# A two-layer streaming encoder: the prompt's latent attention forms its values once a head, and each step turns first and multiplies its weight tiles last

## The edit

The values of a head are multiplied once, after its four query blocks, instead of once a step. The turned weights of a head are collected for all 512 queries (`mla_eT`, and `mla_eM` for the meta keys, two places each), so that a key tile is one matmul over all queries that see it: 5 matmuls a head with 128 to 512 columns in place of 14 with 128. The columns in all stay the same, 1792 a head. The result is copied out once a head. The order of a step on TensorE was scores, late tiles, values of the step before, turning; it becomes scores, turning, at every fourth step the values of the head before, late tiles. Queries and values are read where they lie, and the copies on GpSimd are gone, with their semaphores.

```diff
-        mla_eT, = run(names["ukT"][0], ("mla_eT", [P, 2, QT + 1, P]))
-        mla_vs, = run(names["mla_eT"][1], ("mla_vs", [P, 2, QT + 1, VB]))
-        assert names["mla_vs"][1] <= names["ukT"][1]
-        mla_qs, = run(names["uk"][0], ("mla_qs", [P, 2, SEQ]))
+        mla_eT, = run(names["o_lat"][0], ("mla_eT", [P, 2, QT, SEQ]))
+        assert names["mla_eT"][1] <= names["ukT"][1]
+        mla_eM, = run(names["uk"][0], ("mla_eM", [META, 2, SEQ]))
 ...
-        def mla_scores(u):
-
-            return ps[:, 0:3, :].rearrange("p b n -> p (b n)")[:, 512 * (u % 2):512 * (u % 2) + PM]
-
-        def mla_out(u):
-
-            return (ps[:, 3, 0:P], ps[:, 2, 256:256 + P])[u % 2]
+        def mla_scores(g):
+
+            return ps[:, 0:3, :].rearrange("p b n -> p (b n)")[:, 512 * (g % 2):512 * (g % 2) + PM]
+
+        def mla_out(h):
+
+            return ps[VB * (h % 2):VB * (h % 2 + 1), 3, 0:SEQ]
 ...
             def mla_prompt(l):
                 a = att["mla"]
-
-                def scores(i2, u, first=False):
-                    hh, i = divmod(u, QT)
+                rows = slice(0, NOPE + ROPE)
+
+                def scores(g, first=False):
+                    h, i = divmod(g, QT)
                     n = META + P * (i + 1)
-                    step = l * H * QT + i2 * 2 * QT + u
-                    if i == 0:
-                        e.wait_ge(a["qs"], l * H + i2 * 2 + hh + 1)
-                    e.wait_ge(a["max"], l * H * QT if first else step - 1)
-                    if i == QT - 1 and i2 * 2 + hh:
-                        e.wait_ge(a["out_done"], step - 3)
-                    e.sem_inc(past_wait, 1)
-                    rows = slice(0, NOPE + ROPE)
-                    for c, (lo, hi) in enumerate(((0, min(n, 512)), (512, n))):
+                    e.wait_ge(a["max"], l * H * QT if first else l * H * QT + g - 1)
+                    e.sem_inc(past_wait, 1)
+                    q = qbT[rows, h, META + P * i:META + P * (i + 1)]
+                    for lo, hi in ((0, min(n, 512)), (512, n)):
                         if lo < hi:
-                            last = mm(mla_scores(u)[:, lo:hi], mla_qs[rows, hh, P * i:P * (i + 1)],
-                                      one(kbT[rows, ds(i2 * 2 + hh, 1), lo:hi]), start=True, stop=True)
+                            last = mm(mla_scores(g)[:, lo:hi], q, kbT[rows, h, lo:hi], start=True, stop=True)
                     last.then_inc(a["scores"], 1)
 
-                def turn(i2, u):
-                    i = u % QT
-                    step = l * H * QT + i2 * 2 * QT + u
-                    e.wait_ge(a["p"], step + 1)
-                    e.wait_ge(a["pT"], step)
-                    e.sem_inc(past_wait, 1)
-                    p = ms[:, u % 2]
+                def turn(g):
+                    i = g % QT
+                    e.wait_ge(a["p"], l * H * QT + g + 1)
+                    e.wait_ge(a["pT"], l * H * QT + g)
+                    e.sem_inc(past_wait, 1)
+                    p = ms[:, g % 2]
                     mm(tpt[0][0:META, 0, :], p[:, 0:META], ident, is_transpose=True, start=True, stop=True)
                     for k in range(i + 1):
                         last = mm(tpt[0][:, 1 + k, :], p[:, META + P * k:META + P * (k + 1)], ident, is_transpose=True, start=True, stop=True)
                     last.then_inc(a["turned"], 1)
 
-                def values(i2, u):
-                    hh, i = divmod(u, QT)
-                    step = l * H * QT + i2 * 2 * QT + u
-                    if i == 0:
-                        e.wait_ge(a["vs"], l * H + i2 * 2 + hh + 1)
-                    e.wait_ge(a["pT"], step + 1)
-                    e.wait_ge(a["out_done"], step - 1 if u else step)
-                    if u % QT == 1:
-                        e.wait_ge(a["max"], step + 3)
-                    e.sem_inc(past_wait, 1)
-                    out = mla_out(u)[VB * hh:VB * (hh + 1)]
-                    mm(out, mla_vs[0:META, hh, 0, :], mla_eT[0:META, u % 2, 0, :], start=True, stop=False)
-                    for k in range(i + 1):
-                        last = mm(out, mla_vs[:, hh, 1 + k, :], mla_eT[:, u % 2, 1 + k, :], start=False, stop=(k == i))
+                def values(h):
+                    e.wait_ge(a["pT"], l * H * QT + (h + 1) * QT)
+                    e.wait_ge(a["out_done"], l * H + max(h - 1, 0))
+                    e.sem_inc(past_wait, 1)
+                    v = slice(h * VB, (h + 1) * VB)
+                    mm(mla_out(h), vb_meta[0:META, v], mla_eM[:, h % 2, :], start=True, stop=False)
+                    for k in reversed(range(QT)):
+                        last = mm(mla_out(h)[:, P * k:SEQ], vb_tok[:, k, v], mla_eT[:, h % 2, k, P * k:SEQ], start=False, stop=(k == 0))
                     last.then_inc(a["out"], 1)
 
-                def late_part(i2, u):
+                def late_part(g):
+                    i2, u = divmod(g, 2 * QT)
                     b = B_LATE + i2
                     slot = b % 2
                     k0, k1 = late_units(u)
@@ -740,24 +728,18 @@
                     if k1 == KD:
                         last.then_inc(block_done[slot], 1)
 
-                def two_heads(i2, final):
-                    for u in range(2 * QT):
-                        then = step_after(i2, u, 2, final)
-                        if then and u:
-                            scores(*then)
-                        late_part(i2, u)
-                        if u:
-                            values(i2, u - 1)
-                        turn(i2, u)
-
-                    if not final:
-                        scores(*step_after(i2, 2 * QT - 1, 3, final))
-                    values(i2, 2 * QT - 1)
-
-                for u in range(3):
-                    scores(0, u, first=u < 2)
-                for i2 in range(H // 2):
-                    two_heads(i2, i2 == H // 2 - 1)
+                e.wait_ge(qb_done, l * H + H)
+                e.sem_inc(past_wait, 1)
+                for g in range(3):
+                    scores(g, first=g < 2)
+                for g in range(H * QT):
+                    if 0 < g < H * QT - 2:
+                        scores(g + 2)
+                    turn(g)
+                    if g and g % QT == 0:
+                        values(g // QT - 1)
+                    late_part(g)
+                values(H - 1)
 ...
-                def transposed(i2, u):
-                    i = u % QT
-                    e.wait_ge(a["turned"], l * H * QT + i2 * 2 * QT + u + 1)
-                    e.sem_inc(past_wait, 1)
-                    act(mla_eT[0:META, u % 2, 0, :], tpt[0][0:META, 0, :], ACT.Copy)
-                    act(mla_eT[:, u % 2, 1:2 + i, :], tpt[0][:, 1:2 + i, :], ACT.Copy).then_inc(a["pT"], 1)
+                def transposed(g):
+                    h, i = divmod(g, QT)
+                    cols = slice(P * i, P * (i + 1))
+                    e.wait_ge(a["turned"], l * H * QT + g + 1)
+                    e.sem_inc(past_wait, 1)
+                    act(mla_eM[:, h % 2, cols], tpt[0][0:META, 0, :], ACT.Copy)
+                    act(mla_eT[:, h % 2, 0:i + 1, cols], tpt[0][:, 1:2 + i, :], ACT.Copy).then_inc(a["pT"], 1)
 ...
+                for g in range(2):
+                    exps(g)
+                for g in range(H * QT):
+                    i2, u = divmod(g, 2 * QT)
+                    transposed(g)
+                    if g + 2 < H * QT:
+                        exps(g + 2)
+                    if u == 0 and i2:
+                        late_gate_out(i2 - 1)
+                    if u == 2:
+                        split(l, B_LATE + i2 + 1)
 ...
-                def outputs(i2, u):
-                    hh, i = divmod(u, QT)
-                    e.wait_ge(a["out"], l * H * QT + i2 * 2 * QT + u + 1)
-                    e.sem_inc(past_wait, 1)
-                    rows = slice(VB * hh, VB * (hh + 1))
-                    copy(one(obT[rows, ds(i2, 1), i * P:(i + 1) * P]), mla_out(u)[rows]).then_inc(a["out_done"], 1)
+                def outputs(h):
+                    e.wait_ge(a["out"], l * H + h + 1)
+                    e.sem_inc(past_wait, 1)
+                    copy(obT[VB * (h % 2):VB * (h % 2 + 1), h // 2, :], mla_out(h)).then_inc(a["out_done"], 1)
 ...
+                for g in range(H * QT):
+                    i2, u = divmod(g, 2 * QT)
+                    if g + 1 < H * QT:
+                        finish(g + 1)
+                    if g + 2 < H * QT:
+                        maxima(g + 2)
+                    if g > QT and g % QT == 1:
+                        outputs(g // QT - 1)
+                    if u == 2:
+                        split(l, B_LATE + i2 + 1)
+                    e.drain()
+                outputs(H - 1)
 ...
-                        if not biased:
-                            if first and hh == 0:
-                                e.wait_ge(vb_done, l * (QT + 1) + QT + 1)
-                                e.wait_ge(qa_mm, l * H + H)
```

(105 more changed lines are left out.)

## What the kernel has to compute

```python
def mla_attention(q_nope, q_pe, k_nope, k_pe, v, q_pos, k_pos):
    scale = (NOPE_B + ROPE_B) ** -0.5
    k_chunk = k_pos // CHUNK

    def block(qs, pos):                # 128 queries
        qn, qp = qs
        s = (jnp.einsum("bqhn,bkhn->bhqk", qn, k_nope)
             + jnp.einsum("bqhe,bke->bhqk", qp, k_pe)).astype(jnp.float32) * scale
        mask = k_chunk[None, :] <= (pos // CHUNK)[:, None]
        p = jax.nn.softmax(jnp.where(mask, s, -jnp.inf), axis=-1)
        return jnp.einsum("bhqk,bkhe->bqhe", p, v).astype(v.dtype)
    ...
```

## Where the time went without the edit

| what | value |
|---|---|
| time, median of three runs | 2953.32 us |
| profiled execution, its own time | 2955.57 us |
| span of the profiled execution | 2954.0 us |
| TensorE busy | 2737.9 us (93%) |
| VectorE busy | 1453.4 us (49%) |
| ScalarE busy | 936.7 us (32%) |
| GpSimd busy | 259.6 us (9%) |
| chain that ended last, TensorE's share | 84% |
| chain that ended last, issue | 4% |

### Its profile

The page is one execution under the profiler, slowest core; times in us unless marked ns, Lnnn a source line. Parts: engine busy times, 40 slices in busy tenths (PEclk is TensorE's granted clock), DMA queues, the critical chain, the costliest instruction groups (busy, mean ns, idle before and its releaser), DMA issues.

```text
span 2954.0 us, 53031 instructions
## 1 busy us (share of the span) xinstructions
PE 2737.9 (93%) x17564; PEld 2528.0 (86%) x17564; DVE 1453.4 (49%) x2602; ACT 936.7 (32%) x2032; POOL 259.6 (9%) x684
## 2 busy tenths in 40 slices
PE   6899989989999999999988999898998999999997
PEld 5876779867789899999988668797777989999997
DVE  5644322244455673755647342213445556647375
ACT  3334322345531331222233332233455123223132
POOL 3100100110000110101001001002000001001010
PEclk8989989999999999999989899899999999999998
DMA  3221113431122222222223102145111322222222
GB/s 122 54 67 32 43 47 89 139 108 50 40 72 76 62 78 65 77 66 75 61 66 66 39 25 64 38 125 172 39 48 40 91 69 65 70 75 75 66 71 77
DMA packets 379120, 206.95 MB, mean 70 GB/s; under 512 B 66694, under 2 KB 368892, under 8 KB 378962
## 3 DMA queue, kind: packets, MB, share of 16 engines
q1 hardware_dynamic: 351842, 185.88, 22.5%
q10 hardware_dynamic: 22528, 10.75, 1.2%
q0 software_dynamic: 4592, 8.35, 0.9%
HBM read 186.53 MB, written 20.56 MB: 70 GB/s over the span
## 4 chain that ended last, share of the span: by engine, by line
PE 84%; DVE 5%; issue 4%; ACT 4%; DVEq 2%; DMA 1%; ACTq 0%; SPq 0%; POOLq 0%; POOL 0%
PE ps L610 22%; PE ps L614 21%; PE ps L611 21%; PE ps L727 2%; PE ps L812 1%; PE ps L783 1%; PE ps L698 1%; PE ps L665 1%; PE ps L725 1%; PE ps L668 1%; PE ps L810 1%; DVE w_lo L1735 1%; PE tp L711 1%; ACT d_s L1362 1%; PE ps L919 1%
## 5 line engine op out<-in xcount | busy, mean ns | idle before, releaser
L610 PE MATMUL ps<-hn_hi,w_hi 128*128 128x328 f32 x2848 | 912.1, 327 | 26.4 <-issue 11.1
L611 PE MATMUL ps<-hn_lo,w_hi 128*128 128x328 f32 x2848 | 885.4, 316 | 0.0
L614 PE MATMUL ps<-hn_hi,w_lo 128*128 128x328 f32 x2848 | 667.9, 316 | 0.0
L1735 DVE TENSOR_TENSOR w_lo<-w_raw,w_hi 128x1024 fp32r<-128x1024 f32 x300 | 367.1, 1224 | 516.5 <-ACT w_hi L1277 512.1
L1277 ACT ACTIVATE w_hi<-w_raw 128x1024 fp32r<-128x1024 f32 x300 | 316.6, 1057 | 863.6 <-PE ps L614 644.5
L610 PEld LDWEIGHTS ps<-hn_hi,w_hi 128*128 128x128 f32 x2848 | 545.1, 191 | 52.1 <-issue 46.3
L611 PEld LDWEIGHTS ps<-hn_lo,w_hi 128*128 128x128 f32 x2848 | 546.2, 192 | 1.9
L614 PEld LDWEIGHTS ps<-hn_hi,w_lo 128*128 128x128 f32 x2848 | 491.1, 191 | 0.0
L610 PE MATMUL ps<-s_hi,w_hi 128*128 128x328 f32 x704 | 221.9, 321 | 18.6 <-DVE w_lo L1735 14.1
L611 PE MATMUL ps<-s_lo,w_hi 128*128 128x328 f32 x704 | 221.4, 320 | 0.0
L614 PE MATMUL ps<-s_hi,w_lo 128*128 128x328 f32 x704 | 167.8, 321 | 0.0
(11 more groups left out here) (347 smaller groups left out, 4097.7 us busy)
## 6 DMA issues: line engine op xcount, KB each, us to landing
w_raw<-in_w_in SPq DMA_DIRECT2D x98, 512.0 KB
w_raw<-in_w_up SPq DMA_DIRECT2D x88, 512.0 KB
w_raw<-in_w_down SPq DMA_DIRECT2D x32, 512.0 KB
out<-tok_out ACTq DMA_DIRECT2D x32, 256.0 KB, 2.3
k_past<-in_cache_a_k SPq DMA_DIRECT2D x16, 512.0 KB, 5.2
v_past<-in_cache_a_v SPq DMA_DIRECT2D x16, 512.0 KB, 3.8
w_raw<-in_w_a_br SPq DMA_DIRECT2D x16, 512.0 KB
w_raw<-in_w_out SPq DMA_DIRECT2D x16, 512.0 KB
```

Of the source, the lines that this page charges most:

```text
L610: mm(dst[:, c, :], w_hi[:, slot, k, :], x_hi[:, k, cols], start=(k == 0), stop=False)
L611: mm(dst[:, c, :], w_hi[:, slot, k, :], x_lo[:, k, cols], start=False, stop=False)
L614: last = mm(dst[:, c, :], w_lo[:, slot, k, :], x_hi[:, k, cols], start=False, stop=(k == nk - 1))
L1735: tt(w_lo[:, slot], w_raw[:, slot], w_hi[:, slot].bitcast(F32), ALU.subtract).then_inc(w_split[slot], 1)
```

## Expected

The prediction took TensorE to bound the kernel where the change acts: 15 us from fewer values calls, 11 us from the order and 6 us from the clock sum to 32 us off, giving 2921 us, range 2906 to 2938 us.

## Measured

Run time went down by 0.95%.

The changed kernel took 2925.19 us (median of four runs, 2923.31 to 2927.39) against 2953.37 us: a ratio of 0.9905, 95% interval 0.9888 to 0.9922, or 28 us less.

The account below looks back on a forecast made before the run.

Parts of the forecast that it names:

- TensorE bounds the two latent-attention stages: In the two latent-attention stages TensorE is busy 113.70 of 127.00 and 111.86 of 125.00 us; VectorE and ScalarE under half.
- Fewer values calls: Values multiplication on TensorE: 32 calls a layer become 8; 48 fewer in two layers, about 0.31 us each, save 15 us.
- The order hides the wait for the late block: At each new pair of heads, the head's values cover TensorE's 1.84 us wait for ScalarE; six places, 11 us off.
- A rising clock: Both stages: fewer gaps raise the granted clock from 0.90; a quarter of the missing tenth of 252 us returns, 6 us.
- I think the late tiles and two sets of scores still cover: Between turnings two steps apart: TensorE's other work still hides the chain of maximum, exponent and division, so no loss is counted.
- strongest rival: Chain between turnings uncovered: 0.7 us bare in each of 64 steps, 45 us against 32 gained, 2966 us; slower given 0.03.
- The copies on GpSimd are worth little: GpSimd is busy about a tenth of the stages' time, so removing its copies brings little by itself.
- longer end of the stage: Longer last values call and copy at each stage's end cost about 2 us a layer, set against shorter staged-query and values waits.

## Afterwards

### Why the prediction was right, and which of its terms were not

The forecast was 2921 us, 32 us off; measured were 2925.19 us, 28 us off. The direction and most of the mechanism held. The total came out close in part by luck: two misses cancelled, and about 10 us come from work that the forecast has no term for.

The main cause of the gain is time saved on TensorE in the prompt's latent attention: its two stages went from 122.0 us each to 111.6 and 113.1 us, 19.3 us in all. There are two ways to that saving, the order and the grouped values. With neither of them, but with the rest of the change, the kernel took 2940.3 us; with the new order alone 2921.7 us; with the grouped values alone 2927.6 us. Together, as the change has them, they gave 2925.2 us and not the sum, since together they open a new wait before the turning. The other 9.9 us by which the profiled executions differ lie outside the two stages, where the same matmuls kept TensorE busy for 11.5 us less; no run shows that the change caused this.

- *TensorE bounds the two latent-attention stages.* Right. In every variant TensorE was busy for 89 to 98% of the two stages, VectorE and ScalarE for less than half. That VectorE is idle for half of the time did not keep it from delaying TensorE, as the new wait shows.
- *Fewer values calls: 48 fewer at 0.31 us of start and switch, 15 us.* The size was fair: 2940.3 against 2927.6 us in the old order, 13 us, and 2921.7 against 2900.4 us in the new order once the new wait is mostly covered, 21 us. The 0.31 us was less firm than it looked. Its 0.85 us for eight passes stands in the row of their weight loads; the row of the eight matmuls themselves has 1.09 us. A head's values took 3.30 us at the full clock. Whether the saving comes from fewer calls, fewer weight loads or longer matmuls was not told apart. The page "Perfetto Trace Analysis" of the Trainium skill, section "Optimizing Tensor Performance", says that larger matmuls are more efficient than smaller ones, and the trace agrees: with the same columns, TensorE was busy for 107.3 us in the first layer with calls of 128 columns in the new order, and for 94.2 us with the grouped ones and the late tiles first at one step of eight (granted clock 0.93 and 0.95).
- *The order hides the wait for the late block, which ScalarE must read out of PSUM before the next block's first tile: six waits of 1.84 us, 11 us.* Right in mechanism. The wait, 5.5 us a layer, is gone; ScalarE reads the block while TensorE multiplies the values. The order alone took 2940.3 to 2921.7 us, 19 us by the times and 14 us by the ratios to the kernel before: more than the 11. In the profiled runs of these two kernels TensorE's idle time in the two stages fell by 13.5 us, the values' wait for ScalarE among it (2.0 us a layer), and its busy time by 11.4 us, at a higher clock (0.89 and 0.85 in the two layers against 0.93 and 0.94).
- *A rising clock, 6 us.* Wrong for this kernel: 0.91 stayed 0.91 and 0.90, since low clock followed six of the eight new waits as it had followed the old ones. It rose to 0.95 and 0.96 only where the wait was mostly covered.
- *"I think the late tiles and two sets of scores still cover" the chain of maximum, exponent and division from one turning to the turning two steps later.* This is the step that failed. It holds at most steps, but not at the one in eight where VectorE, in its own order, first waits for ScalarE and then splits a weight block (1.84 and 1.23 us). There the two late tiles and the head's values, the work that could cover the delay, stand behind the turning. TensorE stood idle before the turning for 10.1 and 11.1 us in the two layers, and lost more by the clock behind it. With the late tiles ahead of the turning at that step alone, this idle time fell to 3.6 and 3.7 us and the kernel from 2925.2 to 2900.4 us: the wait cost 20 to 25 us (20 by the ratios, 25 by the times and by the two stages). The forecast named this danger as its strongest rival, spread it thinly over 64 steps and dismissed it, instead of asking at which step VectorE has other work in front.
- *The copies on GpSimd are worth little.* Without the order and the grouping, the rest of the change (no copies on GpSimd, one result copy a head, fewer waits) was still timed at 0.9954 of the kernel before, some 13 us, which the sum had at nothing. The trace shows 3 us less idle time a layer, but the stages of the one profiled run were hardly shorter (121.3 us on average against 122.0); about 11 us of its gain lie outside them, in unchanged work. How much of the 13 us this rest causes stays open. The 2 us a layer that the forecast gave to a longer end of the stage, and set against shorter waits, were not measured apart.

So in the two stages the forecast's 32 us stand against 19.3 us: with the new wait mostly covered they gained 44.6 us, some 13 us more than the sum, and the uncounted wait took 25.3 us of it back.

Nearly half of the price of such a stop lies behind it: in the first layer, covering the waits gave 6.6 us of TensorE's idle time and 5.3 us of its busy time. After one wait of 2.44 us the granted clock was 0.72 over 4.97 us, and eight passes took 3.73 us instead of 2.37 us. The page "TensorE: Matmul & The Clock Gate" of the Trainium skill, section "HAM oscillation — how this bites in real kernels", describes a kernel in which a wait for the next transfer after each burst of matmuls makes the next burst start at the low level. The trace agrees in kind, with other waits: these are for VectorE and ScalarE, shorter than those in the page's example, and not every one was followed by the low level (six of eight in the changed kernel).

### What to carry to other kernels

When work moves within a step, list for each step what every other engine does in front of the result that the moved work awaits; a job done once in eight steps decides, and an average step hides it. Keep independent work (here the late tiles) ahead of an instruction that may wait at such a step, and behind it elsewhere. Two changes that each gain alone may share one piece of cover, so time them together and apart before their gains are added.

### What the runs showed that was not expected

Waits of about 2 us cost more than their length: where they were covered, the idle time before the turning in the first layer fell by 6.5 us, and the stage by 11.9 us with it. But the same wait does not always cost the same: in the changed kernel the granted clock was 0.72 over the 4.97 us behind a wait of 2.44 us in the first layer, and 1.00 behind a wait of 2.44 us in the second. With the old order and grouped values, three of the six waits of 1.55 us at the start of a pair were followed by a lower clock (0.66 over the next 4.97 us); with both parts undone, five of the six (0.55 to 0.68). So part of the difference between two profiled runs may be chance. The spread of equal runs follows the clock as well. With both parts undone, ten runs of the same program went from 2927.85 us at a mean granted clock of 0.954 to 2946.46 us at 0.946.
